# Seven Strassen pairs in place of five in the last down projection

### What does this kernel compute?

```python
def _swiglu(h, w_gate, w_up, w_down):
    return (jax.nn.silu(h @ w_gate) * (h @ w_up)) @ w_down

def reference(x, ...):
    for i in range(DEPTH):                      # DEPTH = 2
        ...                                     # mixer: attention for i = 0, short convolution for i = 1
        x = x + _swiglu(_rmsnorm(x, ffn_norm[i]), ffn_w_gate[i], ffn_w_up[i], ffn_w_down[i])
    return x
```

### What was edited?

The last down projection (layer 1) does seven pairs, kp 6, 8, ... 18, by Strassen's scheme; the first (layer 0) keeps its five. `DN_PAIRS`, `FORM_SLOTS` and `DN_MIXED` become one entry for each layer. The forms of layer 1 lie from the start of the buffer of the turned x; those of layer 0 stay in its second half. The counts of the semaphores follow.

```diff
-        sh = xs[:, KT // 2:, :].rearrange("p k (b t) -> p (k b) t", b=2)
+        sh = xs[:, :, :].rearrange("p k (b t) -> p (k b) t", b=2)
+
+        def form_place(layer, s):
+
+            return 3 * s + (0 if layer else KT)
...
-        DN_PAIRS = (6, 9, 12, 15, 18)
+        DN_PAIRS = ((6, 9, 12, 15, 18), (6, 8, 10, 12, 14, 16, 18))
...
-        FORM_SLOTS = (7, 13, 19, 25, 31)
+        FORM_SLOTS = tuple(tuple(2 * kp - 5 for kp in pairs) for pairs in DN_PAIRS)
...
-        FFN_MIXED, DN_MIXED = len(MIXED_PAIRS), len(DN_PAIRS)
+        FFN_MIXED, DN_MIXED = len(MIXED_PAIRS), tuple(len(pairs) for pairs in DN_PAIRS)
...
-                            mixed_pair(n, kp, DN_PAIRS, LAYER_MIXED * layer + ALL_FFN_MIXED + DN_MIXED * u, hs,
-                                       hidden_mixed, bank_free)
+                            mixed_pair(n, kp, DN_PAIRS[layer], down_mixed(layer, u), hs,
+                                       lambda kp, s, form: hidden_mixed(layer, kp, s, form), bank_free)
...
-                nc.scalar.activation(sh[:, 3 * s:3 * s + 3, 0:P], mixed_hidden[:, 0:3, :],
+                at = form_place(layer, s)
+                nc.scalar.activation(sh[:, at:at + 3, 0:P], mixed_hidden[:, 0:3, :],
                                      ACT.Copy).then_inc(mixed_hidden_hi, 1)
...
-                    for s, kp in enumerate(DN_PAIRS):
+                    for s, kp in enumerate(DN_PAIRS[layer]):
```

More of the change, by code:

```diff
@@ L393, in trunk @@
         CONV_MIXED = sum(map(len, CONV_PAIRS))
-        FFN_MIXED, DN_MIXED = len(MIXED_PAIRS), len(DN_PAIRS)
+        FFN_MIXED, DN_MIXED = len(MIXED_PAIRS), tuple(len(pairs) for pairs in DN_PAIRS)
         ALL_FFN_MIXED = (BLOCKS - 1) * FFN_MIXED + len(LAST_MIXED)
-        LAYER_MIXED = ALL_FFN_MIXED + 2 * DN_MIXED + CONV_MIXED
+        LAYER_MIXED = ALL_FFN_MIXED + 2 * DN_MIXED[0] + CONV_MIXED
         def mixed_of(i):
@@ L409, in conv_evicts, with down_mixed @@
             return EVICTS * (BLOCKS + i) + 2 * DOWN_EVICTS
+        def down_mixed(layer, u):
+            return LAYER_MIXED * layer + ALL_FFN_MIXED + DN_MIXED[layer] * u
         def conv_mixed(i):
-            return ALL_FFN_MIXED + 2 * DN_MIXED + sum(map(len, CONV_PAIRS[:i]))
+            return ALL_FFN_MIXED + 2 * DN_MIXED[0] + sum(map(len, CONV_PAIRS[:i]))
         block = ctx.enter_context(nc.Block())
@@ L736, in x_mixed_last, with hidden_mixed @@
                 return moved_forms[:, form, 0:P], moved_forms[:, form, P:TOK]
-            def hidden_mixed(kp, s, form):
+            def hidden_mixed(layer, kp, s, form):
                 if form == 3:
                     return half(hs, 2 * kp, 1)
-                return sh[:, 3 * s + form, 0:P], sh[:, 3 * s + form, P:TOK]
+                at = form_place(layer, s) + form
+                return sh[:, at, 0:P], sh[:, at, P:TOK]
             def half_slot(slot, kk):
@@ L859, in down @@
                     for j, (kp, side) in enumerate(DOWN_SLOTS):
-                        if kp not in DN_PAIRS:
+                        if kp not in DN_PAIRS[layer]:
                             plain_slot(n, j, kp, side, FT // 2, hs, bank_free,
@@ L864, in down @@
                             if u == 0:
-                                pe.wait_ge(mixed_hidden_ready, DN_MIXED * layer + DN_PAIRS.index(kp) + 1)
-                            mixed_pair(n, kp, DN_PAIRS, LAYER_MIXED * layer + ALL_FFN_MIXED + DN_MIXED * u, hs,
-                                       hidden_mixed, bank_free)
+                                pe.wait_ge(mixed_hidden_ready, DN_MIXED[0] * layer + DN_PAIRS[layer].index(kp) + 1)
+                            mixed_pair(n, kp, DN_PAIRS[layer], down_mixed(layer, u), hs,
+                                       lambda kp, s, form: hidden_mixed(layer, kp, s, form), bank_free)
                         if u == 0 and j == 2:
@@ L1244, in hidden_forms_high @@
                 act.wait_ge(slot_used, S_DN1 if layer else S_DN0)
-                act.wait_ge(hidden_step, 4 * (DN_MIXED * layer + s) + 4)
-                nc.scalar.activation(sh[:, 3 * s:3 * s + 3, 0:P], mixed_hidden[:, 0:3, :],
+                act.wait_ge(hidden_step, 4 * (DN_MIXED[0] * layer + s) + 4)
+                at = form_place(layer, s)
+                nc.scalar.activation(sh[:, at:at + 3, 0:P], mixed_hidden[:, 0:3, :],
                                      ACT.Copy).then_inc(mixed_hidden_hi, 1)
-                nc.scalar.activation(hs[:, 2 * DN_PAIRS[s], P:TOK], mixed_hidden[:, 3, :],
+                nc.scalar.activation(hs[:, 2 * DN_PAIRS[layer][s], P:TOK], mixed_hidden[:, 3, :],
                                      ACT.Copy).then_inc(mixed_hidden_hi, 1)
             def down(layer, first, before):
-                def count(u):
-                    return LAYER_MIXED * layer + ALL_FFN_MIXED + DN_MIXED * u
+                pairs = DN_PAIRS[layer]
                 def take(u):
[L1257 to L1261, removed]
+                    return lambda: take_p1(LAYER_UNITS * layer + BLOCKS + u, first + FT * u, pairs, down_mixed(layer, u))
+                forms = {at: [lambda s=s: hidden_forms_high(layer, s)] for s, at in enumerate(FORM_SLOTS[layer])}
+                unit_slots(first, FT, pairs, down_mixed(layer, 0), merged(before, forms, {TAKE_SLOT: [take(0)]}))
+                unit_slots(first + FT, FT, pairs, down_mixed(layer, 1),
                            merged({TAKE_SLOT: [take(1)]}, {} if layer else two_norm_steps(0)))
@@ L1705, in mix_hidden @@
             def mix_hidden(layer, s):
-                done = DN_MIXED * layer + s
-                k1 = 2 * DN_PAIRS[s]
+                done = DN_MIXED[0] * layer + s
+                k1 = 2 * DN_PAIRS[layer][s]
                 dve.wait_ge(hid_turned, BLOCKS * (layer + 1))
@@ L1723, in mixed_hidden_low @@
             def mixed_hidden_low(layer, s):
-                k1 = 2 * DN_PAIRS[s]
-                dve.wait_ge(mixed_hidden_hi, 2 * (DN_MIXED * layer + s) + 2)
-                tt(sh[:, 3 * s:3 * s + 3, P:TOK], mixed_hidden[:, 0:3, :], f32(sh[:, 3 * s:3 * s + 3, 0:P]), ALU.subtract)
+                k1 = 2 * DN_PAIRS[layer][s]
+                at = form_place(layer, s)
+                dve.wait_ge(mixed_hidden_hi, 2 * (DN_MIXED[0] * layer + s) + 2)
+                tt(sh[:, at:at + 3, P:TOK], mixed_hidden[:, 0:3, :], f32(sh[:, at:at + 3, 0:P]), ALU.subtract)
                 tt(hs[:, k1, TOK + P:], mixed_hidden[:, 3, :], f32(hs[:, k1, P:TOK]),
@@ L1731, in down @@
             def down(layer, first, before):
-                done = LAYER_MIXED * layer + ALL_FFN_MIXED
+                pairs = DN_PAIRS[layer]
                 part_done = out_ready if layer else res_added
@@ L1740, in take @@
                         dve.wait_ge(res_squared, 4 + 8 + 4)
-                    take_mixed(LAYER_UNITS * layer + BLOCKS + u, done + DN_MIXED * (u + 1), down_evicts(layer, u))
+                    take_mixed(LAYER_UNITS * layer + BLOCKS + u, down_mixed(layer, u + 1), down_evicts(layer, u))
                 def add_rows(u):
@@ L1763, in norm @@
                     return {5: [lambda: res_low(2, j, FFN_TURN)], 7: [lambda: res_low(2, j + 1, FFN_TURN)]}
[L1765 to L1768, removed]
+                forms = merged({at: [lambda s=s: mix_hidden(layer, s)] for s, at in enumerate(FORM_SLOTS[layer])},
+                               {at + 1: [lambda s=s: mixed_hidden_low(layer, s)] for s, at in enumerate(FORM_SLOTS[layer])})
+                unit_slots(first, FT, pairs, down_mixed(layer, 0), merged(before, forms, takes(0)))
+                unit_slots(first + FT, FT, pairs, down_mixed(layer, 1),
                            merged(adds(0), {} if layer else norm(0), takes(1)))
@@ L1966, in down @@
                 for u in range(2):
-                    for s, kp in enumerate(DN_PAIRS):
+                    for s, kp in enumerate(DN_PAIRS[layer]):
                         k1 = slice(2 * kp * P, (2 * kp + 1) * P)
                         add_b11(first + FT * u, 2 * kp + 1, 0, 0, w_down[layer][k1, 2 * WIDE * u:2 * WIDE * u + WIDE],
-                                LAYER_MIXED * layer + ALL_FFN_MIXED + DN_MIXED * u + s)
+                                down_mixed(layer, u) + s)
             ffn(0, S_GU0)
```

### What did one profiled run look like?

One profiled execution on the slowest core, in us unless ns is written; L12 is line 12 of the kernel. 1 busy time (PEld: TensorE's weight loads), 2 busy tenths in 40 slices (PEclk: granted clock), 3 DMA queues, 4 the chain that ended last, 5 costly groups with the idle time before them and its releaser, 6 DMA issues.

```text
span 2077.5 us, 27665 instructions
## 1 busy us (share of the span) xinstructions
PE 2061.7 (99%) x9395; PEld 1713.1 (82%) x9395; DVE 1708.2 (82%) x1914; ACT 1178.1 (57%) x1487; POOL 154.4 (7%) x146
## 2 busy tenths in 40 slices
PE   8999999999999999999999999999999999999999
PEld 7888888888888888888888888888888888888887
DVE  5787757999999997866788787579999999978666
ACT  5557756656565655454555554566656565655453
POOL 1122100001000100000000000000001000000000
PEclk9999999999999999999999999999999999999999
DMA  7554456777777776766666775567777777767674
GB/s 240 194 169 156 134 177 202 224 231 209 245 218 235 210 241 194 220 206 218 201 198 205 212 205 195 183 198 228 225 230 210 243 222 233 207 224 213 202 219 146
DMA packets 226721, 432.09 MB, mean 208 GB/s; under 512 B 14432, under 2 KB 21232, under 8 KB 226640
## 3 DMA queue, kind: packets, MB, share of 16 engines
q1 hardware_dynamic: 209328, 399.23, 58.5%
q0 software_dynamic: 17168, 31.75, 8.8%
q10 hardware_dynamic: 144, 0.03, 0.0%
HBM read 428.86 MB, written 2.10 MB: 207 GB/s over the span
## 4 chain that ended last, share of the span: by engine, by line
PE 96%; DVE 2%; ACT 1%; issue 1%; DMA 0%; POOL 0%; SPq 0%; ACTq 0%; DVEq 0%; POOLq 0%
PE ps L723 24%; PE ps L724 24%; PE ps L725 24%; PE ps L523 3%; PE ps L521 3%; PE ps L522 3%; PE ps L583 3%; PE ps L585 3%; PE ps L584 3%; PE ps L537 2%; PE ps L687 1%; PE ps L688 1%; PE ps L689 1%; PE ps L642 1%; DVE w_lo L1347 0%
## 5 line engine op out<-in xcount | busy, mean ns | idle before, releaser
L1347 DVE TENSOR_TENSOR w_lo<-stage,w_hi 128x1024 fp32r<-128x1024 f32 x688 | 832.0, 1223 | 224.2 <-ACT w_hi L952 220.6
L952 ACT ACTIVATE w_hi<-stage 128x1024 fp32r<-128x1024 f32 x688 | 710.0, 1054 | 491.6 <-PE ps L725 364.7
L723 PE MATMUL ps<-w_hi,xs 128*128 128x512 f32 x1122 | 439.4, 392 | 0.4
L725 PE MATMUL ps<-w_hi,xs 128*128 128x512 f32 x1122 | 437.0, 389 | 0.0
L724 PE MATMUL ps<-w_lo,xs 128*128 128x512 f32 x1122 | 436.6, 389 | 0.0
L723 PEld LDWEIGHTS ps<-w_hi,xs 128*128 128x128 f32 x1122 | 210.7, 188 | 44.4 <-DVE gated L1616 1.1
L725 PEld LDWEIGHTS ps<-w_hi,xs 128*128 128x128 f32 x1122 | 210.6, 188 | 44.1
L724 PEld LDWEIGHTS ps<-w_lo,xs 128*128 128x128 f32 x1122 | 210.8, 188 | 42.7
L723 PE MATMUL ps<-w_hi,hs 128*128 128x512 f32 x584 | 227.6, 390 | 0.0
L725 PE MATMUL ps<-w_hi,hs 128*128 128x512 f32 x584 | 227.2, 389 | 0.0
L724 PE MATMUL ps<-w_lo,hs 128*128 128x512 f32 x584 | 227.2, 389 | 0.0
(11 more groups left out here) (215 smaller groups left out, 3088.0 us busy)
## 6 DMA issues: line engine op xcount, KB each, us to landing
stage<-in_w_gate SPq DMA_DIRECT2D x176, 512.0 KB, 4.1
stage<-in_w_up SPq DMA_DIRECT2D x176, 512.0 KB, 5.0
stage<-in_w_down SPq DMA_DIRECT2D x176, 512.0 KB, 4.9
stage<-in_conv_w_in SPq DMA_DIRECT2D x96, 512.0 KB, 4.8
stage<-in_attn_w_in SPq DMA_DIRECT2D x48, 512.0 KB, 4.2
stage<-in_w_gate POOLq DMA_DIRECT2D x86, 256.0 KB, 5.5
stage<-in_attn_w_out SPq DMA_DIRECT2D x32, 512.0 KB, 4.5
stage<-in_conv_w_out SPq DMA_DIRECT2D x32, 512.0 KB, 4.3
```

The costliest lines, as they stand in the source:

```text
L723: pe.matmul(ps[:, bank, :], hi, b_hi, start=start, stop=False)
L725: return pe.matmul(ps[:, bank, :], lo, b_hi, start=False, stop=stop)
L952: nc.scalar.activation(w_hi[:, j % RING, :], stage[:, at, :], ACT.Copy).then_inc(hi_done, 1)
L1347: tt(w_lo[:, p, :], stage[:, stage_at(first + j), :], f32(w_hi[:, p, :]), ALU.subtract).then_inc(lo_done, 1)
```

### What were the times without the change?

| | |
|---|---|
| median of 3 runs | 2075.83 us (2075.61 to 2077.74) |
| the profiled execution: its own time, its span | 2079.43 us, 2077.5 us |
| TensorE busy | 2061.7 us (99%), 9395 matmuls |
| weight loads of TensorE busy | 1713.1 us (82%) |
| VectorE busy | 1708.2 us (82%) |
| ScalarE busy | 1178.1 us (57%) |
| GpSimd busy | 154.4 us (7%) |
| mean granted TensorE clock | 0.998 of full speed |
| chain that ended last, TensorE's share | 96% |
| HBM read | 428.86 MB, 207 GB/s over the span |

### What did the forecast say?

TensorE was taken as the limit where the change acts, with VectorE falling short in unit 0: 2075.8 - 2.7 (matmuls saved) + 5.9 (stalls) + 0.3 (restarts) = 2079.3 us, range 2075.3 to 2081.8.

### Faster or slower?

The kernel needs nearly the same time, 0.19% more.

The kernel with seven pairs takes 2081.01 us (median of 12 runs, 2078.81 to 2082.43), the kernel before, in the same comparison, 2075.98 us (12 runs, 2075.13 to 2079.24). The ratio of the comparison, which is not that of the two medians (1.0024), is 1.0019, 95% interval 1.0011 to 1.0027: slower by 2.3 to 5.6 us.

A forecast was written before the change was run, and what follows sets the result against it.

The forecast's parts named there:

- Gain: Last down projection: two more Strassen pairs in two units remove 12 matmuls, about 2.7 us.
- VectorE's round: Unit 0, last down projection: two pairs take VectorE about 11.8 us against TensorE's 10.2, 1.6 short every round.
- The wait that stays: Unit 0: VectorE's 1.80 us wait for the forms' round trip through ScalarE stays however late VectorE is.
- The lead: Unit 0: VectorE's time in hand from four ring slots: 2.1 us at first Strassen pair, 0.5 second, none third.
- restarts: Unit 0: restarting TensorE after its stalls adds a few tenths, 0.3 us in the forecast.
- Unit 1 and the places of the forms: Last down projection: unit 1 needs some 8 us of VectorE a round, keeps its gain; scattered form places cost nothing.
- The sum: Whole kernel: 2075.8 - 2.7 + 5.9 + 0.3 = 2079.3 us, about 0.17% slower.
- the likelier side: Whole kernel: within 0.2% of the kernel before, chance 0.67; slower by over 0.2% had 0.31, faster 0.02.

### Why was the prediction right?

The main cause of the measured outcome: in the first unit of the last down projection (unit 0) VectorE could no longer keep up with TensorE. There it also makes the forms, the combinations of hidden rows that the Strassen pairs multiply. A round of two pairs of k tiles took VectorE 11.76 us, 1.20 of it a wait for ScalarE, and takes TensorE 10.20. TensorE waited four times for a split of weights, which cost 6.07 us and outweighed the 2.72 us of saved matmuls. It is shown from two sides: with the making of the forms left out the kernel took 2073.4 us, and with all the work kept but ScalarE's next weight copy moved ahead of its part of the forms, and VectorE's last step on them one slot later, 2074.1 us. The kernel before took 2076.1 us beside them; the changed kernel took 2081.0 us against 2076.0 before.

Point by point:

- Gain. Foretold as 12 matmuls, 2.7 us, from start-to-start times and not from the 0.39 us that the trace gives as the duration of one (12 x 0.39 would have been 4.7). The pace was put at 0.225 us, from 222 matmuls in 50 us, which also counts those that reach over the edges of the stretch; the round of three pairs before, 69 matmuls in 15.64 us, gives 0.2267. The trace of the kernel with the copy moved is 2.72 us shorter in the last down projection. Right.
- VectorE's round. Foretold as 11.8 us for two pairs, from the three-pair round before (15.64) less two splits, two short waits and one subtraction that falls into a long wait; measured 11.76. TensorE's 10.2 held as well. Right.
- The wait that stays. The foretelling rested on telling two kinds of idle time of VectorE apart. In the kernel before, waits of 0.45 and 0.38 us (up to 1883.02 and 1885.76) ended with copies by ScalarE that themselves waited for TensorE to free a slot of the ring; they vanished under pressure, as foretold. The wait of 1.80 (up to 1892.30) was the way round through ScalarE, which waits for the forms and copies the next weights only after them; it stayed, as 0.6 us of a subtraction that fell into it and 1.20 of idle time. The copies moved ahead took the 1.20 away, and with it the whole loss. Right, and it is the decisive step. ScalarE before, at those three waits (start, duration, instruction, idle before and its releaser):

```profile
1881.92 1.06 ACT L952 ACTIVATE w_hi<-stage 128x1024 fp32r<-128x1024 f32 x1 [2.44 <-PE ps L725]
1884.66 1.06 ACT L952 ACTIVATE w_hi<-stage 128x1024 fp32r<-128x1024 f32 x1 [1.68 <-PE ps L725]
...
1890.60 0.53 ACT L1246 ACTIVATE xs<-total 128x384 fp32r<-128x384 f32 x1 [3.40 <-DVE total L1721]
1891.03 0.29 ACT L1248 ACTIVATE hs<-total 128x128 fp32r<-128x128 f32 x1
1891.23 2.94 ACT L952 ACTIVATE w_hi<-stage 128x1024 fp32r<-128x1024 f32 x3
```

- The lead. Foretold as lasting to the second Strassen pair, with stalls of 1.1, 1.6, 1.6 and 1.6 us and 0.3 for restarts, 6.2 us in all. Measured: four idle times of 1.09, 1.23, 1.23 and 1.25 before the second slots of the third to sixth pair, 4.8 together. From start to start, restart included, they cost 1.39 and three times 1.56, 6.07 together. So the place and the later stalls were right. The first stall was put 0.3 us too low, and the 0.3 for restarts, for which no row was given, made up for it: that the sum came out right to 0.13 us is in part luck.
- Unit 1 and the places of the forms. Foretold as free of cost. With seven pairs in unit 1 alone the trace is 1.36 us shorter, six matmuls. In the changed kernel the low parts of the forms took 0.55 and 0.28 us, as before. Right.
- The sum. Foretold 2079.3 us, 3.5 over the kernel before; measured 2081.0, by the ratio 3.9 us over (2.3 to 5.6), by the traces of the part that changed 3.35. What was not foretold is the spread of the runs early in the kernel, over 2 us, about as large as the matmuls' gain. That the outcome fell on the likelier side, within 0.2%, is narrow enough to be called luck: the ratio is 1.0019, and its interval reaches 1.0027.

### What carries over to other kernels?

When one engine is full and a second feeds it, compare their times for one round of the repeating pattern, not their busy shares over the kernel. The Trainium skill, in the page Perfetto Trace Analysis, section Identifying the Most-Contended Engine, judges VectorE and ScalarE by occupancy. Here that pointed at nothing: VectorE was at 82% before and 83% after, and in the unit where it broke the pace the faster order had it busier (46.66 of 50 us) than the slower one (45.18). Before making a pattern denser, sort the feeder's idle times by what ended them: those that end with a free buffer (here 0.45 and 0.38 us) are in hand, those that end with a round trip through a third engine (here 1.80 us) are part of the round. And where engines run their steps in program order, look first at what stands behind the step that waits: moving one copy of each round ahead of it gave back here what the change lost, without less work: 2074.1 us in place of 2081.0.

### What did the runs show of the hardware?

The same early work got two different clocks. Busy time by stretch of the kernel before (PE, PEld, DVE, ACT, POOL, clock, DMA, GB/s), and behind it the same of the kernel with the copy moved, whose program is the same there:

```profile
40.00:45.00 5.00, 2.32 (x10) 2.30 (x10) 3.48 (x4) 1.56 (x2) 2.56 (x2) 0.70 0.47 161
45.00:50.00 5.00, 5.00 (x20) 5.00 (x20) 0.94 (x1) 0.94 (x2) 0.00 (x0) 0.62 0.00 0
```

```profile
40.00:45.00 5.00, 2.32 (x16) 2.04 (x15) 3.74 (x4) 1.66 (x2) 2.82 (x3) 1.00 0.50 161
45.00:50.00 5.00, 5.00 (x36) 4.37 (x35) 1.92 (x2) 2.03 (x3) 0.00 (x0) 1.00 0.19 38
```

Between 40 and 45 us TensorE is busy for 2.32 of 5 us in both; in both it had been busy for all of the 5 us before, and then stood idle for 2.68 us, waiting for sums by VectorE. In one execution the mean granted clock was 0.70 in this stretch and 0.62 in the next, between the levels of 1.2 and 2.4 GHz (0.5 and 1.0), and 30 matmuls ran in these 10 us; in the other it stayed at 1.00, and 52 did. The first form of the last down projection came 2.74 us later in the execution with the lower clock (1854.92 against 1852.18). Not all of that need be the clock's. The Trainium skill, in the page TensorE: Matmul & The Clock Gate, section Part 1: The HAM clock gate, gives the gate just these two levels and says that it judges by a window that runs free and does not begin anew with the kernel. The traces agree in so far as the same pause was met by a mean clock of 0.70 once and of 1.00 once; how that window lay in each, they do not show. By contrast, the four waits in unit 0, of 1.09 to 1.25 us, about 11.8 us apart, left the clock at 1.00.
